# Reordering the front of a two-layer hybrid decoder, with three more condition vectors on TensorE

**Profiler page.** The page is one execution under the profiler, slowest core; times in us unless marked ns, Lnnn a source line. Parts: engine busy times, 40 slices in busy tenths (PEclk is TensorE's granted clock), DMA queues, the critical chain, the costliest instruction groups (busy, mean ns, idle before and its releaser), DMA issues.

```text
span 1070.8 us, 10615 instructions; the slowest of 8 cores (984.3 to 1070.8 us)
## 1 busy us (share of the span) xinstructions
PE 571.1 (53%) x3784; PEld 281.2 (26%) x3784; DVE 632.5 (59%) x1404; ACT 140.5 (13%) x275; POOL 491.8 (46%) x401
## 2 busy tenths in 40 slices
PE   3579886779103960378029610864045855600387
PEld 1358776677101220112013100211011113300112
DVE  5796576373878237851758277911793018688901
ACT  3863101021101000110001000000000002210000
POOL 2010000000687577665877567852677200058870
PEclk9779757778556985699559965898569995855698
DMA  8644027999999999999999999999989976889894
GB/s 272 217 141 150 29 99 237 339 318 302 328 327 323 317 333 314 333 320 331 337 334 320 330 325 329 310 333 323 330 288 313 327 290 204 293 289 333 269 299 181
DMA packets 85012, 304.91 MB, mean 285 GB/s; under 512 B 10592, under 2 KB 11232, under 8 KB 84576
## 3 DMA queue, kind: packets, MB, share of 16 engines
q0 software_dynamic: 55296, 200.30, 57.1%
q1 hardware_dynamic: 28368, 102.17, 28.2%
q10 hardware_dynamic: 1296, 1.77, 0.6%
HBM read 305.12 MB, written 0.13 MB: 285 GB/s over the span
## 4 chain that ended last, share of the span: by engine, by line
DMA 39%; PE 25%; issue 16%; DVE 11%; POOL 6%; ACT 2%; ACTq 0%; POOLq 0%; DVEq 0%
DMA big<-u_tab,big 19%; DMA big<-v_tab,big 16%; PE upper L1648 7%; POOL big L618 6%; PE lower L1450 5%; PE lower L1523 3%; PE inner L1535 2%; DMA ring<-w_glu 2%; DMA ring<-w_out 1%; PE upper L1568 1%; DVE pT_before L1214 1%; PE upper L1563 1%; DVE big L1214 1%; PE inner L1665 1%; PE inner L1610 1%
## 5 line engine op out<-in xcount | busy, mean ns | idle before, releaser
L1648 PE MATMUL upper<-big 128*32 128x512 f32 x768 | 292.2, 636 | 338.7 <-DVE big L1224 274.9
L618 POOL DMA_INDIRECT big<-u_tab,big x192 | 244.1, 1271 | 419.8 <-DVE big L1194 210.2
L618 POOL DMA_INDIRECT big<-v_tab,big x192 | 234.0, 1219 | 84.2 <-issue 41.8
L1648 PEld LDWEIGHTS upper<-big 128*32 128x32 f32 x768 | 66.5, 114 | 556.0 <-DVE big L1224 276.9
L1214 DVE SCALAR_TENSOR_TENSOR big<-big 128x1024 bf16<-128x1024 f32 x96 | 117.5, 1224 | 150.9 <-DMA big<-u_tab,big 149.8
L1214 DVE SCALAR_TENSOR_TENSOR pT_before<-big 128x1024 bf16<-128x1024 f32 x96 | 117.4, 1223 | 34.5 <-DMA big<-u_tab,big 33.6
L1450 PE MATMUL lower<-big,ring 128*128 128x160 f32 x384 | 71.4, 354 | 23.1 <-DMA ring<-w_glu 11.7
L1450 PEld LDWEIGHTS lower<-big,ring 128*128 128x128 f32 x384 | 66.4, 231 | 28.8 <-issue 21.6
L1232 DVE COPY big<-upper 128x512 f32<-128x512 f32 x2 | 1.4, 692 | 102.8 <-PE upper L1648 102.8
L899 DVE SCALAR_TENSOR_TENSOR big<-big,c_row 128x1024 f32<-128x1024 f32 x38 | 45.3, 1220 | 13.6 <-DMA big<-w_cond 13.5
L899 DVE SCALAR_TENSOR_TENSOR cond_late<-cond_late,c_row 128x1024 f32<-128x1024 f32 x34 | 40.1, 1220 | 4.0 <-DMA cond_late<-w_cond 3.9
(11 more groups left out here) (292 smaller groups left out, 683.9 us busy)
## 6 DMA issues: line engine op xcount, KB each, us to landing
big<-w_cond SPq DMA_DIRECT2D x54, 512.0 KB, 11.5
cond_late<-w_cond SPq DMA_DIRECT2D x34, 512.0 KB, 11.2
cring<-w_cond SPq DMA_DIRECT2D x30, 512.0 KB, 10.5
ring<-w_in SPq DMA_DIRECT2D x8, 512.0 KB, 6.6
ring<-w_glu SPq DMA_DIRECT2D x8, 512.0 KB, 6.8
ring<-w_out SPq DMA_DIRECT2D x8, 512.0 KB, 14.1
ring<-peer_wq SPq DMA_DIRECT2D x8, 512.0 KB, 9.3
big<-peer_wq SPq DMA_DIRECT2D x8, 512.0 KB, 8.9
```

The lines of the kernel that those rows point to most:

```text
L618: nc.gpsimd.indirect_dma_start(gathered[:, n % GATHERS], None, (U_TAB if table == "u" else V_TAB)[g // SEEN], bass.IndirectOffsetOnAxis(id ...
L1648: done = mm(bank[SUM_BANKS[half]][part, :], spread[:, g % 2, s], gathered[:, k, half * 512:half * 512 + 512], start=s < QUAD, stop=s >= EX ...
```

**Old kernel.**

| | before |
|---|---|
| median of 3 runs | 1072.99 us (1070.25 to 1075.24) |
| profiled execution, its own time | 1072.59 us |
| span of its slowest core | 1070.8 us |
| spans of the cores | 984.3 to 1070.8 us |
| busy PE / DVE / ACT / POOL | 571.1 / 632.5 / 140.5 / 491.8 us |
| chain that ended last | DMA 39%, PE 25%, issue 16%, DVE 11% |
| HBM read | 305.12 MB, 285 GB/s over the span |

**Reference program.**

```python
cond = (silu(c) @ w_cond + b_cond).reshape(B, 16, 1024)          # 16 condition vectors
# layer 0
h = modulate(rmsnorm(x, norm_mix[0]), m[:, 0], m[:, 1])          # h * (1 + scale) + shift
y = s5_mixer(h, ...)       # u = h @ w_in; diagonal complex scan with B, C, D; gelu; * sigmoid(y @ w_glu + b_glu); @ w_out
x = x + m[:, 2] * y
h = modulate(rmsnorm(x, norm_ffn[0]), m[:, 3], m[:, 4])
x = x + m[:, 5] * peer(h, ...)   # query product, top 16 keys, 128 rows of u_tab and of v_tab gathered per token
# shared keys and values, then layer 1: window attention, peer; final norm
```

**Change tried.** Three vectors (24 columns) more, those that scale the mixer's output and modulate the second norm, go to TensorE as row blocks; they are multiplied in the scan, three ahead of it and three in each of seven rounds. 30 instead of 43 columns are done by VectorE in the front, and 14 instead of 25 beside layer 0's gathers. B and the identity are loaded first on ScalarE's queue; C, D and the GLU bias go to SyncE's, behind the first ring blocks. x is multiplied by the reciprocal root before the condition is there, and ScalarE makes the masked shift. The angle tables of the scan are made behind the input of w_in. All eight w_in products come before the rounds. The places and the order of the early loads are new.

```diff
-PE_COLS = 16
-EARLY_COLS = 43
+PE_COLS = 40
+EARLY_COLS = 30
+LATE_VECTORS = (2, 3, 4)
+ROWS_N = KC * len(LATE_VECTORS)
+ROWS_AHEAD, ROWS_ROUND = 3, 3
-BEFORE_GLU, BEFORE_QUERY = 12, 3
+BEFORE_GLU, BEFORE_QUERY = 4, 2
-PHASE_COLS = (0, 5, 8, 8, 4)
+PHASE_COLS = (0, 3, 4, 4, 3)
 # SyncE
             for n in range(SLOTS):
                 load_block(n)
+            for dst, src in ((c_in, s5_c), (dcol[:], s5_d), (bglu[:], b_glu)):
+                sp.dma_start(dst, src).then_inc(s_s5in, 16)
+            rows(2, 3, 4, 5, 6)
...
+            rows(0, 1)
+            for n in range(AT["w_in"] + SLOTS, AT["w_glu"] + SLOTS):
+                load_block(n)
+            rows(7, 8)
+            early(0)
...
+            rows(22, 23)
+            early(5, 8, 6, 9, 10, 11, 7, 12, 13, 14, 15, 16)
+            at = 17
+            for n in range(AT["w_glu"] + SLOTS, len(BLOCKS)):
...
+                if at < EARLY_COLS:
+                    early(at)
+                    at += 1
 # ScalarE
+            act.dma_start(b_in, s5_b).then_inc(s_bin, 16)
             act.dma_start(tt[:], time_d).then_inc(s_tt, 16)
+            act.dma_start(ident[:], ident_d).then_inc(s_tt, 16)
...
+            for ch in range(KC):
+                nc.scalar.activation(shift_in[:, ch], own_mask[:], ACT.Copy, scale=vec(SHIFT[MIX0], ch)).then_inc(s_shift, 1)
 # VectorE
+            into_set(0)
+            into_set(1)
+            inverse_root(0)
+            dve.wait_ge(s_xin, 32)
+            do(v.tensor_tensor(h0, xT[:], NORM_MEM[0][2].unsqueeze(1).broadcast_to([P, KC, T]), ALU.mult))
+            into_set(2)
...
+                v.scalar_tensor_tensor(h0[:, ch], h0[:, ch], gs[:, MIX0, ch:ch + 1], shift_in[:, ch], ALU.mult, ALU.add)\
+                    .then_inc(s_h, 1)
+            into_set(3)
...
 # TensorE
+            def late_block(n):
+                vec_n, kc = n // KC, n % KC
+                if kc == 0:
+                    pe.wait_ge(*((s_evac, KC - 1 + vec_n) if vec_n < 2 else (s_rows, vec_n + 1)))
+                pe.wait_ge(*in_place("row", n))
+                for half in range(2):
+                    at = 32 * (kc % 2 + 2 * half)
+                    last = mm(bank[vec_n % 2][at:at + 32, :], c_pad[:, kc], PLACES[ROW_PLACES[n]][:, half * 512:half * 512 + 512],
+                              start=kc < 2, stop=kc >= KC - 2)
+                last.then_inc(s_rpe, 1)
...
             w_in_product(0)
             w_in_product(1)
+            into_turns(STEP - 1)
+            w_in_product(2)
+            w_in_product(3)
+            pe.wait_ge(s_intoev, 4 * STEP)
             pulses(0)
-            for m in range(2, 6):
+            for m in range(4, KC):
                 w_in_product(m)
+            for _ in range(ROWS_AHEAD):
+                late_block(row)
+                row += 1
             direct_kernels()
-            pulses(1)
-            w_in_product(6)
-            outputs(0)
-            pulses(2)
-            w_in_product(7)
-            outputs(1)
-            for ch in range(3, KC):
-                pulses(ch)
-                outputs(ch - 1)
+            for ch in range(KC - 1):
+                pulses(ch + 1)
+                for _ in range(ROWS_ROUND):
+                    late_block(row)
+                    row += 1
+                outputs(ch)
+            for n in range(len(LATE_VECTORS)):
+                late_vector(n)
             outputs(KC - 1)
```

More of the change, by code:

```diff
@@ L91 @@
 COND_GROUPS = [(0, 1), (2, 3, 4), (5, 6, 7), (12, 13), (8, 9, 10), (11, 14, 15)]
-PE_COLS = 16
-FIRST_COLS = 16
-EARLY_COLS = 43
+PE_COLS = 40
+FIRST_COLS = 40
+EARLY_COLS = 30
 OWN_COLS = 3
 COND_SLOTS = OWN_COLS + 4
-EARLY_WITH = [0] * 8 + [2, 0, 0, 5, 6, 2, 2, 2, 2, 2, 2] + [1] * 13
-GLU_COLS, OUT_COLS, QUERY_COLS = (1, 1, 1, 1, 2, 2, 1, 1), (1, 1, 1, 1, 1, 1, 1, 1), (1, 2, 1, 2, 1, 1, 1, 1)
-BEFORE_GLU, BEFORE_QUERY = 12, 3
+LATE_VECTORS = (2, 3, 4)
+ROWS_N = KC * len(LATE_VECTORS)
+ROWS_AHEAD, ROWS_ROUND = 3, 3
+LATE_ROWS_DONE = [(KC * (_v + 1) - ROWS_AHEAD - 1) // ROWS_ROUND for _v in range(len(LATE_VECTORS))]
+assert ROWS_AHEAD + ROWS_ROUND * (KC - 1) == ROWS_N
+GLU_COLS, OUT_COLS, QUERY_COLS = (2, 1, 1, 1, 1, 1, 1, 1), (1, 1, 1, 1, 1, 1, 1, 1), (1, 1, 1, 1, 1, 1, 1, 0)
+BEFORE_GLU, BEFORE_QUERY = 4, 2
 assert sum(GLU_COLS + OUT_COLS + QUERY_COLS) + BEFORE_GLU + BEFORE_QUERY == EARLY_COLS
-assert sum(EARLY_WITH) == EARLY_COLS - OWN_COLS - 2
-PHASE_COLS = (0, 5, 8, 8, 4)
+PHASE_COLS = (0, 3, 4, 4, 3)
 COND_AT = {}
@@ L182, in build @@
         hT = area(16384, KC, T)
-        cond0 = [area(at, D) for at in (26624, 27648, 28672, 29696, 16384, 17408)]
-        into_state = area(0, STEP, KC, 2, P)
+        cond0 = [area(at, D) for at in (26624, 27648, 28672, 29696, 18432, 19456)]
+        into_state = area(0, KC, STEP, 2, P)
         cosT = area(8192, PAIRS, STEPS_N)
@@ L192, in build @@
         uT = area(18432, KC, STEP, STEPS_N)
-        rest_turns = area(18432, PAIRS, STEPS_N)
+        shift_in = area(18432, KC, T)
         c_wide = area(20480, STEP + 1, 2, PAIRS, 32)
         cond_rows = area(30720, 2, 512)
+        late_rows = area(12288, len(LATE_VECTORS), 512)
         c_part = area(30720, 2, PAIRS, 16)
@@ L293, in build @@
         late.close()
-        EARLY_AGAIN = 11
         act_gelu = sb("act_gelu", [P, 2, EXPERT_SLOTS])
@@ L319, in build @@
         s_const = sem("s_const")
+        s_xin = sem("s_xin")
+        s_bias0 = sem("s_bias0")
+        s_shift = sem("s_shift")
+        s_rpe = sem("s_rpe")
         s_ccol = sem("s_ccol")
@@ L324, in build @@
         s_s5in = sem("s_s5in")
+        s_bin = sem("s_bin")
         s_slot = [sem(f"s_slot{i}") for i in range(SLOTS)]
@@ L424, in build @@
         s_out = sem("s_out")
[L425 to L431, removed]
+        first_places = [cring[:, 0], cring[:, 1], cring[:, 2], scan_cols[:, 0], scan_cols[:, 1]]
@@ new lines, in build @@
+        turn_places = [area(14336, D), area(15360, D)]
+        input_places = [area(16384, D), area(17408, D)]
+        PLACES = first_places + turn_places + input_places + [area(k * D, D) for k in range(KC)] + \
+            [area(8192 + k * D, D) for k in range(4)]
+        FREE_BY = [None] * 5 + [(s_into, 12)] * 2 + [(s_plain, KC)] * 2 + [(s_pulse, k + 1) for k in range(KC)] + [(s_state, 2 * KC)] * 4
+        ROW_PLACES = [5, 6] + [(0, 1, 2, 3, 4, 7, 8)[k % 7] for k in range(ROWS_N - 2)]
+        EARLY_PLACES = [9, 10, 11, 12, 13, 14, 15, 16, 1, 2, 3, 4, 0, 17, 18, 19, 20, 12, 13, 14, 15, 16, 17, 18, 19, 20, 12, 13, 14, 15]
@@ new lines, in build @@
+        assert len(EARLY_PLACES) == EARLY_COLS
+        PLACE_USERS = [[("row", _n) for _n in range(ROWS_N) if ROW_PLACES[_n] == _k] +
+                       [("early", _n) for _n in range(EARLY_COLS) if EARLY_PLACES[_n] == _k] for _k in range(len(PLACES))]
+        CRING_USED = 13
+        s_turn_places = sem("s_turn_places")
+        s_sq_places = sem("s_sq_places")
+        ARRIVAL = {5: (s_turn_places, 2), 6: (s_turn_places, 2), 9: (s_sq_places, 3), 10: (s_sq_places, 3), 11: (s_sq_places, 3)}
@@ new lines, in build, with place_of @@
+        for _k in range(OWN_COLS):
+            ARRIVAL[_k] = (s_cond[_k], 1)
+        for _j in range(len(cond0)):
+            ARRIVAL[len(PLACES) - len(cond0) + _j] = (s_c0[_j], 1 + len(range(_j, 2 * KC, len(cond0))))
+        for _k in range(len(PLACES)):
+            if _k not in ARRIVAL:
+                ARRIVAL[_k] = (sem(f"s_place{_k}"), 1)
+        def place_of(kind, n):
+            k = (ROW_PLACES if kind == "row" else EARLY_PLACES)[n]
+            return k, PLACE_USERS[k].index((kind, n))
@@ L433, in build, with in_place @@
+        def in_place(kind, n):
+            k, use = place_of(kind, n)
+            signal, together = ARRIVAL[k]
+            return signal, 16 * (use + together)
         SOURCE = {"w_in": w_in, "w_glu": w_glu, "w_out": w_out, "peer_q0": peer_wq0,
@@ L463, in build, with into_bank @@
         KV_BANK, KT_BANK, SCORE_BANK, TURN_BANK, TOK_BANKS, SUM_BANKS = 0, 1, 2, 3, (4, 5), (6, 7)
+        def into_bank(i, m):
+            return m + 2 if i == STEP - 1 else m
         def late_place(i):
@@ L470, in late_place @@
             k = (i - EARLY_COLS) % COND_SLOTS
-            return cond_slot[k], s_cond[k], 16 * ((i - EARLY_COLS) // COND_SLOTS + 1)
+            earlier = len(PLACE_USERS[k]) if k < OWN_COLS else 0
+            return cond_slot[k], s_cond[k], 16 * (earlier + (i - EARLY_COLS) // COND_SLOTS + 1)
         block = ctx.enter_context(nc.Block())
@@ L478, in _ @@
             sp.dma_start(c_col[:], c_col_d).then_inc(s_ccol, 16)
[L479 to L482, removed]
+            sp.dma_start(xT[:], x_t).then_inc(s_xin, 16)
+            sp.dma_start(own_mask[:], own_mask_d).then_inc(s_xin, 16)
             def load_first(i):
@@ L499, in load_block, with load_place, rows, early @@
                     .then_inc(s_slot[n % SLOTS], 16)
[L501 to L508, removed]
+            def load_place(kind, n):
+                k, use = place_of(kind, n)
```

(126 more changed lines are left out.)

40 lines of the change are left out of this document (15 added, 25 removed).

**Outcome.** New time over old: 0.9946, so faster.

| | before | after |
|---|---|---|
| median of 20 runs each | 1077.22 us | 1071.41 us |
| ratio, 95% interval | | 0.9946 (0.992 to 0.9972) |
| profiled execution, its own time | 1072.59 us | 1070.68 us |
| span of its slowest core (core 7 in both) | 1070.8 us | 1068.9 us |
| busy PE / DVE / ACT / POOL | 571.1 / 632.5 / 140.5 / 491.8 us | 601.7 / 604.6 / 138.5 / 468.0 us |

What follows compares the result with a forecast made beforehand. The order of PE work was taken to bound the part ahead of the gathers, and DMA the gather stretch. 1073 us less 10 for the front and 18 for the gathers gave 1045 us, range 1031 to 1061.

Steps and rivals of the forecast that it cites:

- front: Ahead of the gathers, where the order of PE work sets the time: 10 us earlier net.
- The start of w_in: First w_in product: about 46 us instead of 68.91, ended by sixteen row blocks and two condition vectors; gain 23 us.
- From there to the end of the scan: First w_in product to scan end: 24 more row blocks on PE, 30 us; scan ends about 7 us later.
- The price of the row blocks: PE in the scan: 24 blocks cost 22 us, up to twice that at low clock; counted as 30 us.
- The loads behind the scan: w_glu and w_out loads, 19.21 and 14.38 us on the chain: of 33.6 us, 17 come back.
- The gathers: Gather stretch, set by DMA: 11 columns of 0.524 MB leave it; 5.8 MB at 326 GB/s is 17.7 us.
- The rival that was named: Clock near half from first rounds to w_out: blocks cost 45 us, front 22 us later, 1077 us; slower 0.05.
- The sum: Whole kernel: 1073 - 10 (front) - 18 (gathers) = 1045 us.

Runs made afterwards that it cites:

- the second profile: A second profiled run of the changed kernel, no edit; its first gather of layer 0 came at 279.9 us, averaged over cores 5 to 7.
- the five edited kernels: The changed kernel with ring loads ahead of columns (1060.25 us), products thin (1075.58), scan loads thin (1045.77), C early (1064.08), products and loads thin (1050.27).

**Why the prediction was wrong by 26 us.**

Forecast were 1045 us (1031 to 1061) as the sum of a front 10 us shorter and gathers 18 us shorter. The measured time is 1071.4 us, 0.5% below the kernel before (ratio 0.9946, 0.992 to 0.9972).

**The start of w_in: right.** It was put at 46 us instead of 68.9, ended by the sixteen row blocks of the first two vectors and no longer by the wait for B. It came at 45.9 us, and three stretches of 8.5 to 9.8 us in which those blocks load stand on the chain ahead of it. One reading under it was wrong: the 13.48 us in which VectorE waited before were not for B alone but for four loads on one semaphore. B's load, issued at 13.4 us, took 12.0 us to land, the GLU bias's, issued at 15.0 us, 17.3 us. In the list of DMA issues of core 7 before (KB each, us to landing):

```profile
wz<-s_b ACTq DMA_DIRECT2D x1, 512.0 KB, 12.0
...
bglu<-b_glu ACTq DMA_DIRECT2D x1, 4.0 KB, 17.3
```

So B had landed at 25.4 us, and the last 6.9 us of the wait were for other loads, which the change also took out of it.

**From there to the end of the scan: the step that failed most.** Only the 24 new row blocks were counted, at 30 us, with the scan's end 7 us later. On core 7 this part grew by 47 us (92.6 to 139.6), and the scan ended 24 us later; in the mean of cores 5 to 7 it grew by 39 to 42 us, and the scan ended 16 to 19 us later. Ahead of the rounds, the sum left out the turn of the fourth B term, now behind w_in's start (2.0 us), PE's idle 8.3 us ahead of the direct kernels, where C's terms waited in ScalarE's order behind evacuations, and the low clock behind that idle time, at which the direct kernels took 6.4 instead of 3.6 us (granted clock 0.56, before 1.00). In the rounds it left out the turning of three new vectors (4.5 us) and what the loads do to PE, told next. With C's terms put earlier the direct kernels came 6 us sooner after w_in's start, and the kernel took 1064.1 us.

**The price of the row blocks: near in size, wrong in kind.** It was put at 30 us of matmul time. The rounds (the scan from the end of its direct kernels to its last output) grew by 30 us on core 7 (54.2 us without w_in's last two products before, 84.3 after) and by 27 in the mean of cores 5 to 7. That the size fits is luck, for most of it is not matmul time. With the new row blocks' products cut to 32 of 512 columns and the loads whole, the rounds were 6 to 7 us shorter (74.6 us in the mean of cores 5 to 7, against 80.9 and 81.2). With the loads cut to a sixteenth and the products whole they were 25 us shorter (55.7 us), and the kernel took 1045.8 us in its one run. So the main cost is the 16.0 MB that travel in the rounds, 5.5 before. Beside them PE waits longer for the 16 KB packets in which its instructions come: these pauses grew from 4.6 to 13.8 us on core 7, and after each of the long ones the granted clock was near 0.5 for some 7 us. With products and loads both thin, the rounds took 59.0 us on core 7 at a clock of 0.57, with whole products 55.7 us at 0.95: without the traffic the dense matmuls cost nothing. The Trainium skill, "TensorE: Matmul & The Clock Gate", Part 1, says that the engine is throttled by default and that activity releases it; the trace agrees, 0.57 against 0.95.

**The loads behind the scan: the second failed step.** Of 33.6 us of w_glu and w_out loads on the chain, 17 were to come back; from the scan's end to the first query product core 7 took 72.9 us before and 68.6 after, a gain of 4 (6 in the mean of cores 5 to 7). The 33.6 us were not all waits: PE worked on earlier products through part of them, and itself waited 16.4 us for these loads before. After, it waited 10.2 us for w_out and 7.2 us for the first block of the query product. PE's waits on core 7 between the two points, before and then after:

```profile
PE lower L1450 <- DMA ring<-w_glu: 11.7, 3, 8.6
...
PE lower L1450 <- DMA ring<-w_out: 4.7, 3, 2.2
```

```profile
PE lower L1529 <- DMA ring<-w_out: 10.2, 3, 3.5
PE lower L1529 <- DMA ring<-peer_wq: 7.2, 1, 7.2
```

The waits for w_glu went, but from w_out's third block on each ring load stood in SyncE's order behind a column load whose place VectorE freed only after a residual of w_out. Residual, column sum, ring load (4.3 us) and product (3.6 to 4.6 us) followed each other in a ring of 10 to 11 us, two blocks in each turn, with the DMA 0.54 busy. The forecast saw that one column travels with each block, and counted its bytes, not its wait. With the eight last columns issued behind later ring blocks the stretch took 52.0 us and the kernel 1060.3 us, at 0.977 of the kernel before (the changed kernel, measured later and also beside the kernel before, was at 0.992). The Trainium skill, "DMA: Bandwidth & Descriptors", in its anatomy of one DMA, says that a semaphore is waited for on the issuing sequencer ahead of the dispatch; the trace agrees, with ring loads issued 0.4 us behind such a wait.

**The gathers: the right mechanism, the size too large.** 11 columns fewer at 326 GB/s were to save 17.7 us between the first gathers of the two layers. The mean of cores 5 to 7 fell from 671.1 to 654.1 us in the first profile, which fits. In the second profile it was 660.9 us, and in the five edited kernels, which all leave the same 11 columns out of this stretch, 660.2 to 665.7 us. So six of seven profiles show 5 to 11 us, and the fit of the first is luck. The kernel before has one profile only; why the bytes saved bring less is not shown.

**The rival that was named** (the clock near half through the scan, 1077 us) was not what happened: the mean clock in the rounds did not fall against the kernel before (core 7: 0.66 in both; core 5: 0.68 before, 0.75 after). The clock was low in stretches, behind each long pause, and the loads set the pauses.

**The sum.** In the mean of cores 5 to 7 a front 10.5 us longer and gathers 17.0 us shorter leave 6.5 us; in the second profile 7.6 and 10.2 us leave 2.6 us. The 20-run medians differ by 5.8 us. The front missed its forecast by 18 to 20 us, of which 9 to 12 arose by the scan's end and the rest behind it. Behind layer 1's first gather another 4 to 6 us were saved, which no experiment explains; the time is that of the slowest core, and which of the cores 4 to 7 that is changes.

**What to carry to other kernels.**

Filling an idle DMA queue is not free where TensorE runs hundreds of small matmuls: look for pauses that the profile puts down to nothing, at fixed places of the program and just behind an instruction packet, and for the clock behind each. Where one engine issues all loads in order, ask of every load what it waits for and which loads stand behind it: a load that waits for the consumer must not stand ahead of one that the consumer's supplier needs. Dense matmuls put between sparse ones may cost less than their own time, since they hold the clock up: here 24 us of them made the rounds 6 to 7 us longer. And a long piece of the chain that names a load is not the time that its reader waited.

**What the hardware showed that was not expected.**

- PE's pauses in the rounds, each ending 1.2 to 1.6 us behind the end of an instruction packet: 13.8, 11.3, 15.4 and 18.7 us in total on cores 7, 6, 5 and 4, single ones up to 4.7 us, beside loads of 189 to 201 GB/s; with the loads thin 2.5 to 4.0 us on cores 4 to 7, beside 21 to 23 GB/s. The Trainium skill, "Runtime: NRT & Kernel Launch", Instruction fetch mechanics, says that instructions are fetched by DMA in blocks of 16 KiB and that this is mostly hidden. The packets' size agrees; mostly hidden they were not here, as the pauses show.
- With the loads thin, 21 row blocks of four 512-column matmul records each shortened the rounds slightly, from 59.0 to 55.7 us, at a granted clock of 0.95 instead of 0.57, though PE was busy for 57.1 of the 59.0 us without them.
